# First block's attention: one scaled probability moved from VectorE to ScalarE, and VectorE's order of work within a unit changed

## The diff under test

The first scaled probability is computed by ScalarE instead of VectorE, before the exponentials of the next unit. VectorE's reciprocal of unit s - 1 stands ahead of the maximum of unit s, and its joining of the two probabilities of unit s - 1 stands behind `at_lo` of unit s - 3. Two semaphores are new.

```diff
@@ ScalarE, step s of the first block's attention
+                    if 1 <= s <= UNITS1:
+                        u = s - 1
+                        act.wait_ge(s_rsum, u0 + u + 1)
+                        if u >= 2:
+                            act.wait_ge(s_tr, u0 + u - 1)
+                        act.activation(att1[:, u % 2, :], prob1[:, u % 2, 0, :], ACT.Copy,
+                                       scale=rsum[:, u % 2, 0:1]).then_inc(s_half, 1)
                     if s < UNITS1:
                         act.wait_ge(s_max, u0 + s + 1)
                         for j in range(2):
@@ VectorE, step s
                 for s in range(UNITS1 + 8):
+                    if 1 <= s <= UNITS1:
+                        u = s - 1
+                        dve.wait_ge(s_exp, u0 + u + 1)
+                        dve.reciprocal(rsum[:, u % 2, :], ssum[:, u % 2, :]).then_inc(s_rsum, 1)
                     if s < UNITS1:
                         h, b = units1[s]
                         dve.wait_ge(s_scores, u0 + s + 1)
...
-                    if 1 <= s <= UNITS1:
-                        u = s - 1
-                        dve.wait_ge(s_exp, u0 + u + 1)
-                        if u >= 2:
-                            dve.wait_ge(s_tr, u0 + u - 1)
-                        dve.reciprocal(rsum[:, u % 2, :], ssum[:, u % 2, :])
-                        dve.drain()
-                        dve.tensor_scalar(att1[:, u % 2, :], prob1[:, u % 2, 0, :], rsum[:, u % 2, 0:1], None, ALU.mult)
-                        dve.tensor_tensor(rsum[:, u % 2, 1:2], rsum[:, u % 2, 1:2], nlam_all[:, l:l + 1], ALU.mult)
-                        dve.drain()
-                        dve.scalar_tensor_tensor(out=att1[:, u % 2, :], in0=prob1[:, u % 2, 1, :],
-                                                 scalar=rsum[:, u % 2, 1:2], in1=att1[:, u % 2, :],
-                                                 op0=ALU.mult, op1=ALU.add).then_inc(s_att, 1)
                     if 3 <= s <= UNITS1 + 2:
                         u = s - 3
                         q = slice(P * units1[u][1], P * units1[u][1] + P)
                         dve.wait_ge(s_thi, u0 + u + 1)
                         remainder(at_lo[:, :, q], ps[:, 4 + u % 2, :].rearrange("p (k n) -> p k n", k=TB),
                                   at_hi[:, :, q]).then_inc(s_tlo, 1)
+                    if 1 <= s <= UNITS1:
+                        u = s - 1
+                        dve.tensor_tensor(rsum[:, u % 2, 1:2], rsum[:, u % 2, 1:2], nlam_all[:, l:l + 1], ALU.mult)
+                        dve.drain()
+                        dve.wait_ge(s_half, u0 + u + 1)
+                        dve.scalar_tensor_tensor(out=att1[:, u % 2, :], in0=prob1[:, u % 2, 1, :],
+                                                 scalar=rsum[:, u % 2, 1:2], in1=att1[:, u % 2, :],
+                                                 op0=ALU.mult, op1=ALU.add).then_inc(s_att, 1)
```

More of the change, by code:

```diff
@@ L344, in build @@
         s_exp = sem("s_exp")
+        s_rsum = sem("s_rsum")
+        s_half = sem("s_half")
         s_att = sem("s_att")
```

## The computation

```python
def diff_attention(q, k, v, lam, lam_init, head_norm):
    ...
        s = jnp.einsum('bqhjd,bkhjd->bhjqk', q_blk, k).astype(jnp.float32) * scale + bias[None, :, None]
        p = jax.nn.softmax(s, axis=-1)
        attn = p[:, :, 0] - lam.astype(jnp.float32) * p[:, :, 1]
        return jnp.einsum('bhqk,bkhe->bqhe', attn.astype(v.dtype), v)
...
    o = rmsnorm(o, head_norm.reshape(ATTN_HEADS, ATTN_V_DIM)) * (1.0 - lam_init)
```

## Baseline

| what | value |
|---|---|
| time, median of 3 runs | 2833.23 us (2832.24 to 2835.91) |
| time of the profiled execution | 2830.71 us |
| its span | 2828.9 us |
| PE, DVE, ACT busy in the span | 92%, 47%, 38% |
| attention of the first layer | about 516 to 600 us of the span |
| bias and maximum, L1390, mean of one (two per unit) | 686 ns |
| exponential, L1008, mean of one (two per unit) | 714 ns |
| first scaled probability, L1402 | 486 ns |
| second one added, L1405 | 752 ns |
| `at_hi`, L1019 | 575 ns |
| `at_lo`, L1187 | 692 ns |
| ACT exponential waits for DVE's negated maximum, 516 to 598 us | 28.1 us in 12 waits |
| DVE `at_lo` waits for ACT `at_hi`, 516 to 598 us | 14.4 us in 13 waits |

### One profiled run, no edit

The page is one execution under the profiler, slowest core; times in us unless marked ns, Lnnn a source line. Parts: engine busy times, 40 slices in busy tenths (PEclk is TensorE's granted clock), DMA queues, the critical chain, the costliest instruction groups (busy, mean ns, idle before and its releaser), DMA issues.

```text
span 2828.9 us, 32377 instructions
## 1 busy us (share of the span) xinstructions
PE 2607.4 (92%) x11338; PEld 2055.2 (73%) x11338; DVE 1319.6 (47%) x2355; ACT 1083.6 (38%) x1594; POOL 1109.1 (39%) x828
## 2 busy tenths in 40 slices
PE   6999999679999999999997799999989997889988
PEld 5887887457887888878874578878756665756656
DVE  5544034645443044440346454430856666556563
ACT  4333133534332143331335343321545442545442
POOL 3544445214544445544452145454512222412222
PEclk9999999789999999999997899999989998999989
DMA  4222233102222222222331022223201111201111
GB/s 154 90 101 92 89 110 113 45 29 91 89 104 89 90 91 102 96 97 90 105 117 45 27 93 89 103 90 120 104 30 60 45 45 45 90 30 46 59 45 60
DMA packets 32858, 226.94 MB, mean 80 GB/s; under 512 B 4096, under 2 KB 4096, under 8 KB 6016
## 3 DMA queue, kind: packets, MB, share of 16 engines
q1 hardware_dynamic: 30816, 218.12, 21.6%
q10 hardware_dynamic: 1952, 7.61, 0.7%
HBM read 223.62 MB, written 2.10 MB: 80 GB/s over the span
## 4 chain that ended last, share of the span: by engine, by line
issue 63%; POOL 37%; POOLq 1%
POOL w_lo L410 37%; POOLq L404 0%; POOLq L408 0%; POOLq L207 0%; POOLq L410 0%; POOLq L1730 0%
## 5 line engine op out<-in xcount | busy, mean ns | idle before, releaser
L410 POOL TENSOR_TENSOR w_lo<-raw,w_hi 128x512 fp32r<-128x512 f32 x824 | 1108.9, 1377 | 1719.3 <-ACT w_hi L840 1718.9
L418 PE MATMUL ps<-h_hi,w_hi 128*128 128x512 f32 x2304 | 937.2, 407 | 32.0 <-POOL w_lo L410 11.2
L419 PE MATMUL ps<-h_lo,w_hi 128*128 128x512 f32 x2304 | 910.0, 395 | 0.0
L420 PE MATMUL ps<-h_hi,w_lo 128*128 128x512 f32 x2304 | 909.7, 395 | 0.0
L840 ACT ACTIVATE w_hi<-raw 128x1024 fp32r<-128x1024 f32 x412 | 413.3, 1052 | 827.6 <-PE ps L420 819.7
L418 PEld LDWEIGHTS ps<-h_hi,w_hi 128*128 128x128 f32 x2304 | 441.1, 191 | 136.0 <-issue 29.5
L419 PEld LDWEIGHTS ps<-h_lo,w_hi 128*128 128x128 f32 x2304 | 441.4, 192 | 97.7 <-issue 9.5
L420 PEld LDWEIGHTS ps<-h_hi,w_lo 128*128 128x128 f32 x2304 | 440.3, 191 | 95.2
L418 PE MATMUL ps<-hid_hi,w_hi 128*128 128x512 f32 x704 | 279.7, 397 | 7.5 <-DVE hid_lo L1187 7.5
L420 PE MATMUL ps<-hid_hi,w_lo 128*128 128x512 f32 x704 | 278.6, 396 | 0.0
L419 PE MATMUL ps<-hid_lo,w_hi 128*128 128x512 f32 x704 | 278.3, 395 | 0.0
(11 more groups left out here) (261 smaller groups left out, 2669.6 us busy)
## 6 DMA issues: line engine op xcount, KB each, us to landing
raw<-in_stream SPq DMA_DIRECT2D x206, 1024.0 KB, 4.9
x_sb<-in_x ACTq DMA_DIRECT2D x1, 2048.0 KB, 10.6
out_x<-x_sb SPq DMA_DIRECT2D x8, 256.0 KB, 2.7
mem_sb<-in_mem ACTq DMA_DIRECT2D x1, 1024.0 KB, 13.5
rec_sb<-in_recip ACTq DMA_DIRECT2D x2, 512.0 KB, 4.8
memn<-in_mem ACTq DMA_DIRECT2D x1, 1024.0 KB, 4.9
dist_sb<-in_dist ACTq DMA_DIRECT2D x2, 448.0 KB, 3.8
mask<-in_masks ACTq DMA_DIRECT2D x1, 512.0 KB, 5.9
```

The costliest lines, as they stand in the source:

```text
L410: ins = gp.tensor_tensor(w_lo[:, s, c], raw[:, s, c], w_hi[:, s, c].bitcast(F32), ALU.subtract)
L418: pe.matmul(dst, l_hi, r_hi, start=first, stop=False)
L419: pe.matmul(dst, l_hi, r_lo, start=False, stop=False)
L420: return pe.matmul(dst, l_lo, r_hi, start=False, stop=last)
```

## Timing with the edit

Change in run time: +1.0%.

| | median us | runs | lowest to highest |
|---|---|---|---|
| kernel before | 2832.86 | 4 | 2832.24 to 2835.91 |
| changed kernel | 2862.69 | 4 | 2858.53 to 2866.24 |

The ratio is 1.0103, with a 95% interval of 1.0085 to 1.012: the change made the kernel 29.8 us slower. The profiled execution of the changed kernel took 2863.46 us, its span is 2861.6 us.

The account below looks back on a forecast made before the run. A ring through VectorE and ScalarE, neither full, was taken to set the pace of the attention. Per layer 12.2 us for 13 steps, 1.5 and 1.3 make 15, 30 in both layers: 2863 us, range 2856 to 2869.

Parts of the forecast that it names:

- The sum: First block's attention: 12.2 us from 13 steps, 1.5 at the start, 1.3 at the end; 15 us per layer, 30 in both.
- a ring through both sets the pace: First block's attention: maximum and negation 1.58, exponentials 1.44, at_hi 0.60, at_lo 0.62; 4.24 us from maximum to maximum.
- That the scaling taken from VectorE was worth nothing: Steps of the attention: VectorE already idled 0.51 us ahead of at_lo, so the 0.5 us scaling was free already.
- That the copy given to ScalarE fits under the maximum: Attention steps: ScalarE's new copy, about 0.6 us, fits where ScalarE waited 2.23 us, except in two guess steps per layer.
- the two steps of a layer in which ScalarE also makes the first guesses: Guess steps of each layer: ScalarE is the later engine, so its copy costs 0.6 us in place of 1.0.
- The ring's growth of 1.0 us: Ahead of the next maximum: product 0.23 to the join's start, join about 0.67, reciprocal about 0.1; ring grows 1.0 us.
- The start of the stage, 1.5 us per layer: Start of each layer's attention: first reciprocal waits for the first exponentials ahead of the second maximum, 1.5 us.
- Behind the last unit, 1.3 us: End of each layer's attention: copy, at_hi and at_lo between reciprocal and join where one scaling stood, 1.3 us.
- The 13 steps with the ring: Attention steps of each layer: 11 grow by 1.0 us and 2 by 0.6, 12.2 us per layer.

## Looking back

### Why the prediction was right, and where it was off

The prediction gave 2863 us with a range of 2856 to 2869; the kernel took 2862.69 us. The direction, the cause and the time came out as forecast. The sum behind it was not right in every term: a normal step was sized too low, by 0.15 us, and the close agreement of the time is in part luck, as the sum below shows.

**The main cause.** In the first block's attention neither VectorE nor ScalarE is full; a ring through both sets the pace: VectorE's maximum, ScalarE's two exponentials, ScalarE's `at_hi`, VectorE's `at_lo`, and then the next maximum. Before, VectorE's scaling of the first probability and the join (the instruction that scales the second one and adds the first) filled the time in which it would otherwise have waited for the exponentials. The change put the join behind `at_lo`, the last link of the ring, so it became a link itself. A normal step (one maximum to the next, without guesses or norm) grew from 4.24 to 5.38 us, and with the late join as the only edit to the kernel before it grew to 5.39 us. That kernel took 2851.17 us, 18.3 of the 29.8 us; with the join put back beside the exponentials, and everything else of the change left in, the kernel took 2837.58 us. The 8.4 us by which its two stages are still longer than before are those of the early reciprocal, 5.4 us when it was moved alone, and 3.0 us for the copy on ScalarE.

**That the scaling taken from VectorE was worth nothing.** This held. VectorE idled 0.51 us ahead of `at_lo` while it still had the scaling to do, so the scaling of 0.49 us could leave without a gain. With the join beside the exponentials and the reciprocal early, a normal step took 4.31 us whether VectorE scaled (2834.85 us in all) or ScalarE did (2837.58 us); VectorE's idle time ahead of `at_lo` was 0.79 us in the first and 1.18 us in the second. VectorE's busy time in the first layer's stage fell from 68.7 to 61.4 us while the stage grew by 16.7 us.

**That the copy given to ScalarE fits under the maximum.** It held in normal steps: the copy of the scaled first probability ran for 0.72 us and ScalarE still waited 0.94 us after it. The duration was put at 0.6 us from `at_hi`; the copy, which takes its scale from a column of memory, measured 0.72, of which 0.63 stood in line where `at_hi` followed it directly (606.47 to 607.10 in the lines below). The Trainium skill, "ScalarE: Activation LUTs", section "What ACT_TABLE_LOAD costs", says that each such operand adds about 93 ns, which makes an estimate of 0.71 us for 512 elements; the trace agrees with its 0.72. In the two steps of a layer in which ScalarE also makes the first guesses of a reciprocal root, `at_hi` to `at_hi` went from 6.59 to 7.20 us (first one of the first layer), 0.61 us, as forecast.

**The ring's growth of 1.0 us.** This is the step of the prediction that was sized too low. It added product, join and reciprocal by the distances between starts, 0.23, 0.67 and 0.1. Measured were 1.14 to 1.15; the term that was off is the last one, 0.26 from reciprocal to maximum where 0.1 was put. With only two slots for the exponentials, the maximum writes into the slot that the previous join reads, and waits for that join's end. Before, `at_lo` stood between the two and the wait was over when it was reached; now only the reciprocal stands there. In the changed kernel the join starts at 540.50 and lasts 0.75 us, to 541.25, and the next VectorE instruction behind the reciprocal starts at 541.39. Where a head's norm stands between join and maximum, the gap isn't there. The timeline of VectorE in the changed kernel, after such a norm:

```profile
579.02 0.69 DVE L1196 TENSOR_TENSOR h_lo<-hraw,h_hi 128x512 fp32r<-128x512 f32 x1
579.63 0.16 DVE L1393 RECIPROCAL rsum<-ssum 128x2 f32<-128x2 f32 x1
579.71 0.69 DVE L1403 CUSTOM_DVE_ANT_0 prob<-ps,bias 128x512 f32<-128x512 f32 x1
```

The maximum follows the reciprocal by 0.08 us there, not by 0.26. With a third slot for the exponentials (`prob1`) the gap was 0.08 us in normal steps as well, the step 5.20 us, and the kernel took 2855.52 us. That is 7.2 us less than the changed kernel. The stages were 5.2 us shorter, of which the gap, in nine steps per layer, makes about 3 us; the rest is not explained. The Trainium skill, "Perfetto Trace Analysis", section "DVE / Act Engine Instruction (TENSOR_ADD, Activation, etc)", says that the reported end of such an instruction is the acknowledgement of its last write, behind which the semaphore still has to spread; the trace agrees, with 0.14 us from the join's end to the start of what waited for it.

**The start of the stage, 1.5 us per layer.** Held. The early reciprocal made the second maximum wait for the first exponentials; two steps later the changed kernel stood 1.58 us behind the kernel before. With the early reciprocal alone it was 1.57 us.

**Behind the last unit, 1.3 us.** This was the forecast for the longer way from the last reciprocal to the last join. Before, it took 0.88 us:

```profile
592.00 0.16 DVE L1400 RECIPROCAL rsum<-ssum 128x2 f32<-128x2 f32 x1
...
592.88 0.75 DVE L1405 SCALAR_TENSOR_TENSOR att<-prob,rsum,att 128x512 f32<-128x512 f32 x1
```

In the changed kernel the timeline of all engines shows:

```profile
606.28 0.16 DVE L1393 RECIPROCAL rsum<-ssum 128x2 f32<-128x2 f32 x1
606.47 0.72 ACT L1012 ACTIVATE att<-prob,rsum 128x512 f32<-128x512 f32 x1 [5.20 <-DVE rsum L1393]
607.10 0.58 ACT L1028 ACTIVATE at_hi<-ps 128x512 fp32r<-128x512 f32 x1
...
607.71 0.69 DVE L1196 TENSOR_TENSOR at_lo<-ps,at_hi 128x512 fp32r<-128x512 f32 x1 [1.27 <-ACT at_hi L1028]
...
608.32 0.15 DVE L1416 TENSOR_TENSOR rsum<-rsum,nlam_all 128x1 f32<-128x1 f32 x1
...
608.90 0.75 DVE L1419 SCALAR_TENSOR_TENSOR att<-prob,rsum,att 128x512 f32<-128x512 f32 x1 [0.44 <-issue]
```

That is 2.62 us (606.28 to 608.90), 1.74 more; copy, `at_hi` and `at_lo` stand in line as forecast, and 0.44 us in front of the join are idle time that nothing in the profile explains. In the second layer, reciprocal to join took 2.28 us, 1.40 more.

**The sum.** Forecast were 15 us per layer, the traces show 16.7, 33.5 us in both layers against 30. The 13 steps with the ring were put at 12.2 us; they grew by 12.2 from the fourth maximum to the last and by another 0.9 from there to the last reciprocal, 13.1 in each layer. The start gave 1.6 and the end 1.7 and 1.4; another 0.2 us in the first layer and 0.7 in the second lie behind the last join, on the way to the output projection, and their cause is not shown. Yet the medians differ by 29.8 us. The profiled executions themselves differ by 32.8 us (2863.46 and 2830.71), and the one of before was 2 us faster than its median. In the other kernels, too, the median stands less far from that of before than the stages grew: by 4.7 for 8.4 us with the join put back beside the exponentials, 18.3 for 22.3 with the late join alone, 2.0 for 5.4 with the early reciprocal alone, 22.6 for 28.3 with the third slot. What is left of a span without the two stages came to 2638.2 us before and to between 2634.3 and 2639.1 in the five others, in no order that goes with the edits. One profiled execution of each kernel can't tell whether the rest of the kernel gains something or whether it is the spread of single executions, which was 7.7 us over four runs of the changed kernel. This stays open. The predicted time so agreed with the median to 0.3 us partly by luck: stages forecast 3.5 us too short met a difference of 3.7 us, the other way, that no step of the prediction had.

**Parts that don't add up.** The late join alone (22.3 us of stage growth) and the rest of the change without it (8.4) make 30.7; both together made 33.5. Nearly all of the other 2.8 us, 2.6, is behind the last maximum: each alone lengthens the way from the last maximum to the output projection by 0.2 to 1.4 us, both together by 2.8 and 3.0. Only together do the copy, `at_hi` and `at_lo` all stand between the last reciprocal and the last join, and that distance holds 1.8 of the 2.6 us; where the other 0.8 us come from is not shown.

### What to carry to other kernels

Look for the ring before moving work: note for one steady step which instruction each engine waits for, and put nothing behind the last link of the ring that could run while the engine waits for the other one. Taking work from an engine that already idled in that step bought nothing here; where its remaining instructions stood in its program decided. When two instructions of one engine that share a buffer slot move next to each other, count the wait for the first one's end, here 0.18 us a step, or give the buffer a slot more.

### What the runs showed that I had not expected

A wait of VectorE for its own instruction just before the last cost 0.18 us per step: with it the maximum started 0.26 us behind the reciprocal, without it 0.08, and the start of the waiting instruction lay 0.14 us behind the reported end of the join. With the late join alone the normal step came out at 5.39 us, practically the 5.38 of the full change, although the latter also has the reciprocal in its ring: the reciprocal fits into that wait and is free there, while with the join beside the exponentials it cost 0.07 us a step (4.24 to 4.31).
